# Expert blocks planned in half blocks by rank, and first loads issued in another order

### Which function is being tuned?

```
experts = g_idx[:, None] * EXPERTS_PER_GROUP + top_i        # (n_tok, 2)
h = jax.nn.silu(xb @ w1[e]) * (xb @ w3[e])                  # 1024 -> 512
y = h @ w2[e]                                               # 512 -> 1024
out[token] += gate * y
```

### What does the change do?

The rooms are counted in units of 32 rows. `ROOM` lists them by rank: 10, 6, 6, fourteen of 4 and fifteen of 2 in layer 0; three of 6, twelve of 4 and seventeen of 2 in layer 1 (4 units are a block of 128 rows). `ORDER` lists groups of experts by the room that each wants; an expert of 6 or 10 units fills one or two blocks and half of another, and that half is shared with an expert of 2. The first unit of each rank and its room come to the device as a row of numbers, `k_room`; VectorE looks them up by rank. Rows of a block are those of its place in the order.

Beside that: in the input stage SP issues the weight chunks and gain rows in place of ACT, and what belongs to the latent condition is loaded and folded one step later. In attention ACT loads the first queries, POOL the five small rows and, once the keys of the first group are in, the values; keys of tokens that the first part does not need are loaded behind, and the second part's queries during the first part. The zeros are written in the scan stage, in pieces of 256 KB.

```
+UNIT = 32
+ROOM = [[10, 6, 6] + [4] * 14 + [2] * 15,
+        [6, 6, 6] + [4] * 12 + [2] * 17]
-ORDER = ["THDHDHSSSHSSSHSSSHSSSHSSS", "DHDHDHSSHSSSHSSHSSSHSSHS"]
+ORDER = [["62", "4", "22", "4", "A2", "4", "4", "4", "22", "4", "4", "4", "22", "22", "4", "62", "4", "4", "22",
+          "4", "4", "22", "4"],
+         ["62", "22", "62", "22", "4", "4", "4", "4", "22", "4", "4", "22", "4", "22", "4", "4", "62", "22", "4", "4",
+          "4", "22"]]
+BLOCKS = [sum(-(-sum(int(c, 16) for c in g) // 4) for g in o) for o in ORDER]
...
 def input_projection_phase
-        gain = hT[1][:].rearrange("p t n -> p (t n)")
+        gain = pre[:, 0:2, :].rearrange("p j c -> p (j c)")
...
                 load_x(0)
-                sp.dma_start(gain, bc("g_mix")).then_inc(g_in, 16)
-                for j in (1, 0):
...
+                sp.dma_start(gain, bc("g_mix")).then_inc(g_in[1], 16)
+                load_mod(1)
                 sp.dma_start(ident[:], ins["k_ident"]).then_inc(ident_in, 16)
+                for c, (c0, n) in enumerate(C_CHUNKS):
+                    load_w(c0, c, ATT, n)
...
                     if i == -1:
+                        load_mod(0)
                         for buf, src in consts:
                             sp.dma_start(buf[:], src).then_inc(c_in, 16)
+                        for at, n, name in ((0, 4, "a_q_gain"), (4, 2, "a_k_gain")):
...
+                    if i == NT - 1:
+                        for c, (c0, n) in enumerate(A_CHUNKS):
+                            sp.wait_ge(prod, chunks_before(i) + c + 1)
+                            load_w(c0, c, 0, n)
...
             def _(act):
-                for c, (c0, n) in enumerate(C_CHUNKS):
-                    load_w(c0, c, ATT, n)
...
-                    if i == NT - 1 and c < len(A_CHUNKS):
-                        load_w(A_CHUNKS[c][0], c, 0, A_CHUNKS[c][1])
...
             def _(dve):
-                dve.wait_ge(g_in, 16 * 5)
+                def set_gain(j):
+                    dve.wait_ge(g_in[j], 16 * (2 + j))
...
+                set_gain(1)
...
+                    if i == 0:
+                        set_gain(0)
...
 def attention_phase
+                        if first and n == 0:
+                            for g in range(GROUPS):
+                                load_keys(g, 0, pt.keys, k_in)
                         if not last:
-                            queries(i + 1, 1 - par)
+                            load_queries(sp, pt, i + 1, 1 - par)
+                        elif n + 1 < len(PARTS):
+                            load_queries(sp, PARTS[n + 1], 0, 0)
+                        if first and n == 0 and pt.keys < TOK:
+                            for g in range(GROUPS):
+                                load_keys(g, pt.keys, TOK - pt.keys, k_more)
...
             def _(pool):
-                pool.dma_start(V[:], net.v.rearrange("(t p) n -> p t n", p=P)).then_inc(v_in, 16)
+                for j, src in enumerate(("b_lq1", "b_lq2", "b_lk1", "b_lk2")):
+                    pool.dma_start(lam_in[:, j, :], ins[src][layer].partition_broadcast(P)).then_inc(c_in, 16)
...
-                    pool.dma_start(net.ye[min(BLOCKS) * P:].rearrange("(b p) n -> p b n", p=P),
-                                   zero[:].unsqueeze(1).broadcast_to([P, NB - min(BLOCKS), D])).then_inc(ye_clear, 16)
+                pool.wait_ge(k_in[0], 16 * 8)
+                pool.dma_start(V[:], net.v.rearrange("(t p) n -> p t n", p=P)).then_inc(v_in, 16)
...
             def _(act):
+                load_queries(act, PARTS[0], 0, 0)
+                act.dma_start(ident[:], ins["k_ident"]).then_inc(ident_in, 16)
...
             def _(pe):
-                pe.wait_ge(c_in, 16 * 6)
-                pe.wait_ge(v_in, 16)
+                pe.wait_ge(ident_in, 16)
...
+                                if first and g == 1 and pt.k0 == 0:
+                                    pe.wait_ge(v_in, 16)
...
 def scan_phase, gpsimd
+                if layer == 0:
+                    pool.memset(zero[:], 0.0).then_inc(zero_set, 1)
...
+                    for b in range(min(BLOCKS), NB):
+                        if (b - min(BLOCKS)) % 3 == 0:
+                            pool.wait_ge(top_done, min(PAIRS, (b - min(BLOCKS)) // 3 + 1) * PAIR)
+                        for c in range(D // CW):
+                            pool.dma_start(net.ye[b * P:(b + 1) * P, c * CW:(c + 1) * CW], zero[:]
+                                           ).then_inc(ye_clear, 16)
...
+def strips(block):
+
+    out = []
+    for p, lo, hi, _, _ in block:
+        while lo < hi:
+            m = next(m for m in (128, 64, 32) if lo % m == 0 and lo + m <= hi)
+            out.append((p, lo, lo + m))
+            lo += m
+    return out
...
 def expert_phase
-                dve.tensor_scalar(tmp[:], rank[:], float(nT + nD + nS), 64.0, ALU.min, ALU.mult)
...
+                dve.tensor_tensor(grid, rank[:].unsqueeze(2).broadcast_to([P, NE, NE]),
+                                  e_row[:].unsqueeze(1).broadcast_to([P, NE, NE]), ALU.is_equal)
+                dve.drain()
+                dve.tensor_tensor(grid, grid, room_row[:].unsqueeze(1).broadcast_to([P, NE, NE]), ALU.mult)
+                dve.drain()
+                dve.tensor_reduce(tmp[:], grid, AX.X, ALU.add)
...
-                def product(bank, xs, ws, nt, cols):
-                    m = P // len(ws)
+                def product(bank, xs, w, tiles, nt, cols):
                     for t in range(nt):
-                        for j, w in enumerate(ws):
...
+                        for p, lo, hi in tiles:
+                            mm = pe.matmul(ps[lo:hi, bank, :], xs[:, t, lo:hi], w[p % 3][:, t, cols],
+                                           start=(t == 0), stop=(t == nt - 1), skip_group_check=len(tiles) > 1)
```

More of the change, by code:

```diff
@@ L2071, in expert_phase @@
     n = NT - t0
[L2072 removed]
+    blocks = expert_plan(layer)[0]
     K = len(blocks)
@@ L2130, in expert_phase, with done_in @@
         XB, UP, DN, TH = 0, 2, 4, 6
+        def done_in(k):
+            return sum(final for *_, final in blocks[k])
         def overflow(eng, block):
@@ L2204, in _ @@
                 pool.wait_ge(table_done, 1)
-                for k, (row0, _, _, _) in enumerate(blocks):
+                for k in range(K):
                     b = k % NX
@@ L2513, in put_out @@
                     for c in range(2):
-                        mm = product(DN + c, hT, ws, HF, slice(c * 512, (c + 1) * 512))
+                        mm = product(DN + c, hT, w2, strips(blocks[k]), HF, slice(c * 512, (c + 1) * 512))
                     mm.then_inc(down, 1)
@@ L2518, in _ @@
                 turn_x(xg[0])
-                for k, (_, pos, first, final) in enumerate(blocks):
+                for k in range(K):
                     pe.wait_ge(xT_done, k + 1)
```

195 lines of the change are left out of this document (95 added, 100 removed).

### What did one profiled run look like?

One profiled execution on the slowest core, in us unless ns is written; L12 is line 12 of the kernel. 1 busy time (PEld: TensorE's weight loads), 2 busy tenths in 40 slices (PEclk: granted clock), 3 DMA queues, 4 the chain that ended last, 5 costly groups with the idle time before them and its releaser, 6 DMA issues. The chain is left out here.

```text
span 5216.6 us, 91144 instructions
## 1 busy us (share of the span) xinstructions
PE 4360.9 (84%) x37874; PEld 2559.6 (49%) x37874; DVE 2263.2 (43%) x3060; ACT 1221.1 (23%) x2005; POOL 452.7 (9%) x407
## 2 busy tenths in 40 slices
PE   5688868978889795999956988699688879599993
PEld 0344434657777453444423444366577765344441
DVE  0265525756656553111132655377455556311113
ACT  0122115752222110010101221177222222001011
POOL 0033320000000000000010333100000000000001
PEclk7899977989999896999978999799899989699997
DMA  9567552013222334899965575400322223489995
GB/s 388 178 162 206 154 195 69 22 50 109 60 60 61 137 125 176 331 378 394 406 241 197 160 212 153 121 27 18 118 59 59 77 61 142 185 331 378 410 405 210
DMA packets 253650, 941.94 MB, mean 181 GB/s; under 512 B 38604, under 2 KB 101580, under 8 KB 226664
## 3 DMA queue, kind: packets, MB, share of 16 engines
q1 hardware_dynamic: 195032, 757.72, 39.5%
q0 software_dynamic: 23616, 93.86, 6.4%
q10 hardware_dynamic: 34640, 84.96, 4.2%
HBM read 727.72 MB, written 169.44 MB: 172 GB/s over the span
## 5 line engine op out<-in xcount | busy, mean ns | idle before, releaser
L755 PE MATMUL ps<-w,hT 128*128 128x480 f32 (+1 forms) x2240 | 910.5, 566 | 23.9 <-DMA hT<-s_hT 22.5
L2497 PE MATMUL ps<-w,xT 128*128 128x512 f32 (+1 forms) x2272 | 796.1, 597 | 7.5 <-DVE xT L2438 7.5
L755 PEld LDWEIGHTS ps<-w,hT 128*128 128x128 f32 x2240 | 436.3, 197 | 475.3 <-issue 425.1
L2497 PEld LDWEIGHTS ps<-w,xT 128*128 128x128 f32 (+1 forms) x2272 | 313.5, 169 | 443.0 <-issue 432.5
L2443 DVE TENSOR_TENSOR sg<-sg,ps 128x512 f32<-128x512 f32 x56 | 38.5, 687 | 1088.4 <-ACT sg L2239 1088.4
L2497 PE MATMUL ps<-w,hT 128*128 128x512 f32 (+1 forms) x1136 | 394.8, 594 | 3.3 <-ACT hT L2230 3.3
L1074 DVE TENSOR_REDUCE nm<-ps 128x1 f32<-128x1280 f32 (+1 forms) x216 | 295.8, 1369 | 174.5 <-PE ps L1165 174.4
L1165 PE MATMUL ps<-KT,qs 32*128 32x512 f32 (+3 forms) x1200 | 283.3, 589 | 95.6 <-DMA KT<-s_qkT 71.3
L1032 ACT ACTIVATE work<-ps,nm 128x1280 f32<-128x1280 f32 (+1 forms) x216 | 265.8, 1231 | 119.4 <-DVE nm L1074 115.2
L2009 PE MATMUL ps<-w_out,yT 128*128 128x512 f32 x576 | 255.0, 601 | 16.1 <-ACT yT L1857 16.1
L2497 PEld LDWEIGHTS ps<-w,hT 128*128 128x128 f32 (+1 forms) x1136 | 154.7, 168 | 203.8 <-issue 198.5
(11 more groups left out here) (292 smaller groups left out, 5477.9 us busy)
## 6 DMA issues: line engine op xcount, KB each, us to landing
w<-in_e_w SPq DMA_DIRECT2D x192, 2048.0 KB, 15.4
wt<-in_w_mod SPq DMA_DIRECT2D x16, 3072.0 KB, 25.5
s_ye<-yo ACTq DMA_DIRECT2D x56, 512.0 KB, 10.7
w<-in_w_in ACTq DMA_DIRECT2D x12, 1920.0 KB, 17.8
ra<-s_scan SPq DMA_DIRECT2D x160, 128.0 KB, 2.7
kb<-s_scan SPq DMA_DIRECT2D x160, 128.0 KB, 2.7
x<-s_x SPq DMA_DIRECT2D x36, 512.0 KB, 7.8
pf<-po SPq DMA_DIRECT2D x20, 840.0 KB, 5.3
```

What stands on the lines that cost most here:

```text
L755: mm = pe.matmul(ps[:, c, 0:n], hT[i % 2][:, t, :], w[:, c, t, 0:n], start=(t == 0), stop=(t == DT - 1))
L2497: mm = pe.matmul(ps[j * m:(j + 1) * m, bank, :], xs[:, t, j * m:(j + 1) * m], w[:, t, cols], start=(t == 0), stop=(t == nt - 1), skip_grou ...
```

### How fast was the old version?

| | us |
|---|---|
| median of 3 runs | 5239.36 |
| lowest, highest | 5226.63, 5248.02 |
| profiled execution | 5218.35 |
| its span | 5216.6 |
| stage starts, layer 0: input, attention, scan | 138.6, 731.3, 1142.7 |
| mix, experts, combine | 1743.3, 1958.6, 2690.8 |
| stage starts, layer 1: input, attention, scan | 2753.3, 3340.0, 3674.2 |
| mix, experts, combine | 4287.1, 4465.7, 5145.7 |

### What happened to the run time?

Change in run time: -2.8%.

| | before | after |
|---|---|---|
| median, us | 5234.24 (4 runs) | 5086.54 (4 runs) |
| lowest, highest | 5226.63, 5248.02 | 5079.04, 5093.12 |
| profiled execution | 5218.35 | 5082.37 |
| its span | 5216.6 | 5080.5 |

The ratio is 0.9715, with a 95% interval of 0.9687 to 0.9742: 148 us by the medians, where 148.4 were forecast against the profiled execution. The two profiled executions stand 136 us apart, since that of before lay some 16 us under its median and that of after 4. One execution each of e10_clear_back (5193.80 us, at a mean granted clock of 0.872, where its others have 0.907 to 0.909) and of e11_fine_even (6458.72 us, at 0.633) stands apart, and the numbers given for these two kernels leave it out.

What follows compares the result with a forecast made beforehand. TensorE was taken to set the expert block time, weight loads a close second, and first loads and small vector steps the stage starts. Terms summed to -148.4 us: profiled 5218.35 becomes 5070, as a median 5091, range 5050 to 5150.

Steps and rivals of the forecast that it cites:

- Blocks: Expert stages: two blocks fewer a layer, less a small cost for more shared blocks; -87.8 us together.
- Weights: Expert stages: the same weight loads in less time; layer 0 fits, layer 1 barely; +4 us, bounds 0 and 44.
- rival that weights become the bound: Expert stages: at a mean of 352 GB/s layer 1 gains nothing, layer 0 still does; 5131 us, chance 0.11.
- Plan: Ahead of the first block's gather: longer place steps on VectorE and a longer overflow list; +7.3 us.
- Input, start: Input stage opening: SP issues x first, ACT's square comes earlier, second x queues behind weights; -26.9 us over both layers.
- Input, second product: Input stage: attention weights move from ACT to SP, behind stores and the load of hT; +3 us in all.
- Attention, layer 0: Opening without the clear, fewer loads ahead: first maximum at +15, second part's first score at +66; -38 us.
- Attention, layer 1: Opening: queries on ACT's queue, values behind first keys, five small loads bound the first maximum at +15 to +18; -11 us.
- Clear in the scan: Scan stage: 32 blocks of zeros written in 64 pieces, covered by slack in the loads; +1 us, bounds 0 and +40.
- Rooms too small: Rival, expert stages: overflow trios run, at least 112 us a layer; chance 0.02 for one layer, 0.02 for both.

Runs made afterwards that it cites:

- e10_clear_back: Changed kernel with the overflow rows' zeros written at attention's opening again, behind the values, not in the scan; 5121.71 us, median of three.
- e11_fine_even: Changed kernel with rooms of any number of 32-row units, one strip width per block, experts' ends spread, 24 and 23 blocks; 4976.68 us, ratio 0.9525.
- e1: Kernel before with only the new expert plan put in, input, attention and scan left as they were; 5144.68 us, ratio 0.9855.
- e8: Changed kernel with the second half of every expert weight left out of its load, zeros in its place; one execution, 5089.08 us.
- e12: e11_fine_even with layer 1 in 22 blocks for 23, in another order; layer 0 the same; 4990.59 us, ratio 0.9542.
- e4: Changed kernel with the second x issued ahead of the fourth weight chunk, first hT and attention weights ahead of the last tile's stores; 5075.53 us, ratio 0.972.
- e7: Changed kernel with the identity first on ACT's queue and the other groups' keys held until the first group is in; 5086.27 us, ratio 0.9729.
- e9: Changed kernel with the room of layer 0's largest expert cut from ten units to eight, so overflow blocks run; one execution, 5249.21 us.

### Why was the prediction right, step by step?

Between the two profiles 136 us were gained, where 148.4 were forecast; most of the 12 that are missing are layer 1's attention (7 us) and the experts (3.7). That the medians, whose executions spread over 21 and 14 us, came within 1 us of the forecast is luck.

- **Blocks**, -87.8 forecast. Four blocks went: layer 0's sigmoids span 44.5 us less (619.82 us before by the earlier trace rows, not 619.79; 22.14 a block stands), layer 1's 37.6, with the weights in it. Right; e1 shows the three expert terms without the loads.
- **Weights**, +4 in layer 1. The spacing of 22.39 instead of 22.13 makes 6.2 over the stage, and e8 gives 5.4, all from one wait, before the sixth sigmoid. Right in place and size. The rival that weights become the bound was wrong at this size, and right at 22 blocks (e12).
- **Plan**, +7.3. The place steps take 5.19 us for 2.11 in layer 0; the first sigmoid stands 3.6 and 3.9 us later after the stage's start. 7.5 in all: right. (The 15.2 us of the earlier trace rows are the longest wait from the first weight on; over the whole stage VectorE's plan makes one of 16.6.) Blocks, weights and plan come to -72.8 between the starts of the expert and the combine stages, for -76.5.
- **Input, start**, -26.9. ACT's square at +3.6 (near +6 forecast), transposes at +36.6 and +36.8 (+35): 12.8 and 10.7 gained, 23.5. The new wait is where I put it, the second x behind the weights, and e4 shows it; the gain was put a little too high.
- **Input, second product**, +3. TensorE stands 14.95 us there, for 4.17 before. I had the first chunk behind hT in mind. What I missed is that SP comes to both only after stores that wait for the last tile: the chunk's buffer was free at 465 and its issue stands at 489.21. From the second tile's transposes to this product the stage became 9.9 and 10.9 us longer, but from there to its end 10.9 and 10.3 shorter. In layer 0 that is a second wait on hT of 7.0 us that is gone, 1.0 on a vector step, and 2.8 less in the matmuls; the prediction counted none of these. So the term came out near 0 because two errors cancel, and that the stages together gained 23.9 us, the 23.9 forecast, is luck in part.
- **Attention, layer 0**, -38. First maximum at +16.1 (+15), second part's first score at +64.5 (+66); the stage is 36.1 us shorter. Right, and e10 splits it into about 14 for the clear and the values and 22 for the order; in e10's order the clear does not hold up the first maximum.
- **Attention, layer 1**, -11. The first maximum came 6.0 us earlier and the stage is 4.0 shorter, though stages of the same code differ by up to 8.8. This is the mis-sized term. I let the five small rows bound the first maximum, at +15 to +18; but layer 1's first keys are as long as ever, and they land at +19.3. I read the earlier trace rows, which show the small rows, and did not carry over what the earlier trace rows show for layer 0, that the wait on keys is the longest. e7's order won 1.4 us at the opening and lost it at the next group.
- **Clear in the scan**, +1. No wait appeared; that stage's +12.9 goes with the granted clock, and the unchanged scan of layer 1 gave back 9.7; whether the clear has a part in the clock is open.
- **Rooms too small**: did not happen, and e9 prices it at 142 us a layer, where I had said at least 112. My sum took 37 us a block, from single durations; it is 49, in series, with 18.6 us of waiting for weights in each, on average.

### What carries over to other kernels?

When work is packed more tightly, try the order of the work as well as counting its bytes: with the same 24 blocks and three buffers, one order of experts left 37.8 us of waits at 371 GB/s, and another none at 399. Cut a matrix product that shares TensorE into strips of one width, and check it in the timeline (7.07 us against 15.95). And a wait named in the profile is worth removing only after asking what is next: three of the waits here went, and the stage kept its length.

### What was not expected of the hardware?

- Strips of 64, 32 and 32 columns take 997 ns a trio (15.95/16), a pair of 64 443 ns, four of 32 442 ns.
- A wait of 9.06 us makes the product behind it 2.1 us longer: the granted clock is 0.58 in its first 5 us, against 1.00 before the wait and in the 4 us that follow. In the changed kernel a wait of 3.60 us makes the product behind it 1.7 us longer. In e9, with 18 to 19 us of waiting per block, the granted clock is 0.78 over the 148 us of the trio.
- The scan's length moves between 597 and 622 us with its granted clock (0.91 to 0.96) while its instructions and waits stay the same.
